# The first two weight blocks of a hybrid layer issued from ScalarE's queue

## The edit

ScalarE issues the transfers of blocks 0 and 1 (C and h of part 0) as its first instructions, on its own queue, and SyncE's loop leaves them out; its next transfer after the own tokens is then part 2 of x. Slots, semaphores and all later transfers are as before.

```diff
+EARLY = 2
 SLOTS = 8
...
-                    load(n)
+                    if n >= EARLY:
+                        load(n)
                     n += 1
                     if n in X_LOAD_AT:
...
                     act.activation(t, bank, ACT.Abs_reciprocal_sqrt, bias=eps[:, 0:1]).then_inc(root_ok, 1)
 
 
+                for n in range(EARLY):
+                    item = plan.loads[n]
+                    act.dma_start(raw(item), d["w_" + item[0]][item[1]]).then_inc(w_in[n], 16)
                 act.wait_ge(made, 3)
                 act.activation(sig[:, 0:1], eps[:, :], ACT.Abs_reciprocal_sqrt)
                 for half in range(2):
```

## The computation

```python
def in_projection(x, norm_g, w_in, b_in, q_norm_g, k_norm_g):
    xn = rmsnorm(x, norm_g)
    p = jnp.einsum('btd,de->bte', xn, w_in) + b_in
    b_c, c_c, h_c, z_c, q, k, v, z_s, g_c, g_s = jnp.split(p, SPLIT_OFFSETS, axis=-1)
    q, k = rmsnorm(q, q_norm_g), rmsnorm(k, k_norm_g)        # by head, 8 heads of 128
    ...
# y_c = silu(z_c) * (b_c * causal_depthwise_conv3(c_c * h_c))
# A[t,s] = sigmoid(z[t,s]) * prod_{s<j<t} (1 - sigmoid(z[t,j])),  z = q.k / sqrt(128),  s < t
# y_s = silu(z_s) * (A v)
# m = sigmoid(g_c) * (y_c @ w_conv_o) + sigmoid(g_s) * (y_s @ w_sb_o);  y = x + m @ w_o
```

## Where the time went without the edit

| | before |
|---|---|
| time, median | 442.07 us (lowest 441.91) |
| profiled execution: own time / span of its slowest core | 442.95 / 441.1 us |
| TensorE matmul busy | 425.3 us (96%) |
| VectorE / ScalarE busy | 246.2 us (56%) / 174.1 us (39%) |
| read from HBM | 63.71 MB, 149 GB/s over the span |
| chain that ended last | TensorE 91%, transfers 5%, VectorE 2% |

### One profiled run, no edit

One profiled execution on the slowest core, in us unless ns is written; L12 is line 12 of the kernel. 1 busy time (PEld: TensorE's weight loads), 2 busy tenths in 40 slices (PEclk: granted clock), 3 DMA queues, 4 the chain that ended last, 5 costly groups with the idle time before them and its releaser, 6 DMA issues.

```text
span 441.1 us, 7602 instructions; the slowest of 8 cores (438.1 to 441.1 us)
## 1 busy us (share of the span) xinstructions
PE 425.3 (96%) x3118; PEld 417.6 (95%) x3118; DVE 246.2 (56%) x470; ACT 174.1 (39%) x292; POOL 7.4 (2%) x32
## 2 busy tenths in 40 slices
PE   1998999989999999999999999999999999999997
PEld 1998999989999999999999999999999999998997
DVE  2635642896746666476475485557548456553221
ACT  2143257434543733633543353463345345231000
POOL 4000000000000000000000000000000000000000
PEclk9999999999999999999999999999999999999999
DMA  7999999975106005303501613630731161156981
GB/s 204 327 323 330 316 319 324 293 214 192 48 7 206 39 7 120 126 7 79 168 6 23 224 48 97 184 115 2 188 111 50 54 198 49 37 169 182 313 258 41
DMA packets 21538, 66.12 MB, mean 150 GB/s; under 512 B 2528, under 2 KB 5856, under 8 KB 21504
## 3 DMA queue, kind: packets, MB, share of 16 engines
q1 hardware_dynamic: 21504, 65.64, 48.1%
HBM read 63.71 MB, written 1.92 MB: 149 GB/s over the span
## 4 chain that ended last, share of the span: by engine, by line
PE 91%; DMA 5%; DVE 2%; issue 1%; ACT 1%; SPq 0%; DVEq 0%; ACTq 0%
PE own_bank L434 35%; PE group L496 14%; PE group L498 14%; PE group L497 14%; PE own_bank L551 4%; PE group L517 4%; DMA w_ring<-in_w_z_c 3%; DMA own_x<-in_x_own 1%; PE group L538 1%; PE group L509 1%; PE group L508 1%; PE group L539 1%; PE group L537 1%; PE group L597 0%; PE group L569 0%
## 5 line engine op out<-in xcount | busy, mean ns | idle before, releaser
L434 PE MATMUL own_bank<-own_x_normed,w_ring 128*128 128x144 f32 (+1 forms) x992 | 127.2, 286 | 3.1 <-ACT small L694 1.1
L434 PEld LDWEIGHTS own_bank<-own_x_normed,w_ring 128*128 128x128 f32 x992 | 124.0, 189 | 4.3 <-issue 2.8
L496 PE MATMUL group<-x_hi,w_kv_hi 128*128 128x352 f32 x384 | 124.6, 324 | 0.4 <-issue 0.4
L498 PE MATMUL group<-x_hi,w_kv_lo 128*128 128x352 f32 x384 | 123.4, 321 | 0.0
L497 PE MATMUL group<-x_lo,w_kv_hi 128*128 128x352 f32 x384 | 123.2, 321 | 0.0
L496 PEld LDWEIGHTS group<-x_hi,w_kv_hi 128*128 128x128 f32 x384 | 72.1, 188 | 1.1 <-issue 0.9
L497 PEld LDWEIGHTS group<-x_lo,w_kv_hi 128*128 128x128 f32 x384 | 72.3, 188 | 0.0
L498 PEld LDWEIGHTS group<-x_hi,w_kv_lo 128*128 128x128 f32 x384 | 72.1, 188 | 0.0
L1015 DVE TENSOR_TENSOR k<-group,x_rstd 128x352 f32<-128x352 f32 x24 | 12.5, 523 | 45.6 <-PE group L498 45.6
L762 ACT ACTIVATE k_squared<-k,constants 128x352 f32<-128x352 f32 x24 | 14.2, 590 | 56.9 <-DVE k L1015 56.9
L772 ACT ACTIVATE v_turned<-v_turned,constants 128x352 f32<-128x352 f32 x24 | 13.3, 584 | 56.8 <-DVE v_turned L1015 56.8
(11 more groups left out here) (142 smaller groups left out, 518.3 us busy)
## 6 DMA issues: line engine op xcount, KB each, us to landing
x<-in_x SPq DMA_DIRECT2D x8, 528.0 KB, 12.1
w_ring<-in_w_C SPq DMA_DIRECT2D x8, 512.0 KB, 11.6
w_ring<-in_w_h SPq DMA_DIRECT2D x8, 512.0 KB, 11.7
w_ring<-in_w_B SPq DMA_DIRECT2D x8, 512.0 KB, 11.7
w_ring<-in_w_z_c SPq DMA_DIRECT2D x8, 512.0 KB, 11.8
w_ring<-in_w_q SPq DMA_DIRECT2D x8, 512.0 KB, 10.9
w_ring<-in_w_k SPq DMA_DIRECT2D x8, 512.0 KB, 5.8
w_ring<-in_w_v SPq DMA_DIRECT2D x8, 512.0 KB, 7.8
```

The lines of the kernel that those rows point to most:

```text
L434: mm = pe.matmul(o, raw(key)[:, k * P:(k + 1) * P], r, start=k == 0, stop=k == KC - 1)
L496: pe.matmul(o, wh[:, m % 2, k, :], xh[:, k, cols], start=k == 0, stop=False)
L498: mm = pe.matmul(o, wl[:, m % 2, k, :], xh[:, k, cols], start=False, stop=k == KC - 1)
```

## Expected

The start was taken as bound by the own tokens and the transfer engines. Plus 1.5 us at the start, minus up to 1.5 of 1.99 in waits, plus a few tenths gave no measurable change: 442.4 us, range 440.8 to 444.2.

## Timing with the edit

Run time went up by 0.88%.

| | before | changed |
|---|---|---|
| time, median | 442.18 us | 445.81 us (445.68 to 446.36) |
| ratio of the times | | 1.0088, interval 1.0072 to 1.0104 |
| profiled execution: own time / span of its slowest core | 442.95 / 441.1 us | 445.81 / 443.9 us |
| ScalarE's second square of own tokens begins, mean of the 8 cores (latest) | 6.5 us (7.8) | 10.9 us (12.3) |
| TensorE's first weight product begins, mean of the 8 cores (latest) | 9.6 us (10.4) | 13.5 us (14.9) |

The kernel is slower by 0.9%, clear of its interval. The median of before, 442.18 us, is that of five executions; the 442.07 us further up is that of the first three. The profiled pair differs by 2.86 us in its own times and by 2.8 us in the spans; the medians differ by more, 3.6 us, because the profiled execution of before was 0.8 us above its median.

The account below looks back on a forecast made before the run.

Parts of the forecast that it names:

- What bounds the start: At the start, TensorE's first weight product waits for the own tokens' second half and its chain, until 10.60 us, not for weights.
- The delay of the own tokens: At the start, 1.05 MB of weights compete with the own tokens: some 1.5 us later with an even share at 320 GB/s.
- The idle reserve: First 10 us, 194 GB/s at share 0.73: part of the added bytes uses empty time, everything behind some tenths sooner.
- What is absorbed: TensorE's waits at 27.09, 35.95 and 43.23 us, together 1.99 us, shrink by up to 1.5 us.
- a weight block lands by the stream: The block TensorE awaited at 35.95 us, 14.97 us in a full queue, lands by the stream's bytes, not by TensorE's start.
- The other side: Both blocks go wholly ahead of the own tokens, none of the 3.3 us is absorbed: 445.4 us; no separate chance given.

## Review

### Why the prediction missed

The main cause is shown: 1.05 MB of weights, sent beside the own tokens, took the transfer engines' time from them. Their second half was in use 4.4 us later in the mean of the cores (ScalarE squared it at 10.9 us instead of 6.5), and TensorE's first weight product, which needs it, began 3.9 us later. With one block instead of two that square came at 9.1 us, with both blocks and SyncE's following transfers held back still at 10.1, and with the same two blocks in the same queue but behind the own tokens at 6.4 us; with only the constants (70 KB) in the second queue it stayed at 6.5. The time went from 442.18 to 445.81 us; with one block alone it rose by 0.2%.

- What bounds the start. The prediction said that the first weight product hangs on the second half of the own tokens and not on the weights. Right for the chain read there, the slowest core's: the 4.5 us of later landing appear in full at the first product, 10.60 to 15.09 us. Three of the eight cores of before did wait 0.7 to 2.0 us for block C, but their own tokens came early; none began its first product later than 9.8 us.
- The delay of the own tokens. Here is the step that failed: "with an even share I expect some 1.5 us". It was 4.4 us in the mean and 4.5 on the slowest core. The sharing did not protect the own tokens: from 4 to 8 us the weights took 73% of the bytes (0.71 of 0.97 MB), and on every core both blocks had landed before the second half, on the slowest one at 7.6 and 12.0 us against 12.3. With equal bytes for both queues, only about as much of the weights as the 0.67 MB of own tokens and constants would have gone ahead, and the second block could not have landed first. And the price was taken at 320 GB/s, the rate of a later stretch, where the engines moved 242 GB/s between 4 and 8 us; 1.05 MB at 242 GB/s are 4.3 us, close to the measured delay.
- The idle reserve. The prediction counted on a first stretch that was not full, a transfer share of 0.73. It was hardly filled: the first 10 us moved 190 GB/s with two queues and 194 with one on the slowest cores, 200 and 193 in the mean of the eight, or 0.07 MB more. Most of the idle share could not be used: of the 2.7 us that a share of 0.73 leaves over, 1.6 lay in the first 2 us (share 0.20, 19 GB/s), when transfers had barely begun. The second queue brought few bytes sooner, it mostly changed whose they were.
- What is absorbed. Up to 1.5 of 1.99 us of waits were expected to shrink, and on the slowest cores 1.72 us came back, so the size was about right there; in the mean of the eight cores it was less, 0.9 us (first product 3.9 us later, span 3.0 us longer). The two waits for weight blocks (0.24 and 0.68 us) vanished. The reading that a weight block lands by the stream and not by TensorE's start held for the landing, not for the issue: the issue of the z_c block that TensorE had waited for at 35.95 us moved with TensorE, from 20.94 to 25.16 us, but the transfer took 9.8 us instead of 15.0, so it landed about 1 us sooner. The 1.07 us for ScalarE did not shrink at all, since ScalarE works behind TensorE's products and moves with them. The rest: the same 192 matmuls took 23.88 us in one stretch instead of 24.42 in three, and the first 32 took 6.33 us instead of 6.60.
- The other side. The rival, both blocks wholly ahead of the own tokens, was named with 445.4 us, and the time was 445.81. Its first half held: both blocks did go ahead. Its sum came near by luck: 4.5 us with 1.7 absorbed, and not 3.3 with none.

The Trainium skill, DMA: Bandwidth & Descriptors, section Issuing engines are not separate DMA queues, says that transfers issued by different engines run on the same 16 transfer engines and interleave, and that issuing from several saves only the sequencers' time. The trace agrees: 193 GB/s with one queue and 200 with two over the first 10 us, in the mean of the cores, and a landing that moved by 4.4 us.

In its section Queues, rings and completion order the same page says that a transfer engine takes turns between the queues that have work for it, a whole packet of descriptors at a time. The runs agree that the queues take turns (what the profile counts as a packet is one row here). With both blocks beside the own tokens, the transfers landed in this order on all eight cores: first half, block C, constants, block h, second half. With one block it was first half, C, constants, second half; with the own tokens and constants in ScalarE's queue and all the rest in SyncE's it was C, first half, h, constants, a part of x, second half. So one, two and three transfers of some 0.5 MB were ahead of the second half, and its square came 2.6, 4.4 and 6.8 us later than before.

How long a turn lasts stays open. Each of these transfers has 128 rows, so turns by row and turns by whole transfer give the same order. With the two blocks sent as four transfers of 256 rows of 1 KB the delay was 2.9 us. Turns by row would put 384 KB of weights ahead, an estimated 1.6 us at the 240 GB/s of the changed kernel. Turns by transfer would put 512 KB ahead, both parts of block C; but the second part landed 0.1 to 1.2 us behind the second half on every core. Neither fits as it stands.

It also stays open why the kernel that sent only the constants by ScalarE's queue was 0.4% faster than the kernel before, some 1.7 us. Its second half was issued 0.5 us sooner, and the latest first product of its eight cores began at 9.8 us instead of 10.4 (in the mean 9.2 instead of 9.6); that explains 0.6 us at most.

### What to carry to other kernels

Here a second queue gave no second set of transfer engines (193 and 200 GB/s): at a start that waits for bytes, ask which transfer the first computation behind needs, and how many bytes on any queue pass while it is under way, priced at the rate of that very stretch. A small transfer on the chain, with a serial tail behind it (here 2.8 us of square, sum and mean), goes first, with no large transfer beside it on another queue; weights that are needed only at the end of that tail go directly behind it, as in the kernel before (issued by ScalarE only after the own tokens had landed, C kept TensorE waiting for 5.9 to 7.1 us). A late start costs less than its size where the next stage waits for a stream that keeps flowing (4.5 us became 2.8 on the slowest cores, 3.9 became 3.0 in the mean), and the first to vanish are the waits for the stream, not those for engines that follow the product.

### What the runs showed of the hardware

The transfer rate at the start hardly depends on the number of queues and is low: in the mean of the eight cores 193 GB/s with one queue and 200 with two in the first 10 us, against 320 and 309 from 17 to 30 us on the slowest cores. In the four kernels that sent one or both blocks beside the own tokens as transfers of 128 rows, the two queues' transfers landed in turn, one from each, on all eight cores. Cutting rows of 4 KB into 1 KB packets, with four transfers instead of two, moved the weights' part of the bytes between 4 and 8 us from 73% to 47%. Moving 70 KB of constants with rows of 556 bytes to the other queue made the kernel faster by 0.4% (0.9942 to 0.998), where the same place used for 1.05 MB made it slower by 0.9%.
